# Input projection weights loaded by columns, own places for four x blocks, and more expert copies ahead of the attention

**Profiler page.** The page is one execution under the profiler, slowest core; times in us unless marked ns, Lnnn a source line. Parts: engine busy times, 40 slices in busy tenths (PEclk is TensorE's granted clock), DMA queues, the critical chain, the costliest instruction groups (busy, mean ns, idle before and its releaser), DMA issues.

```text
span 1872.9 us, 30385 instructions; the slowest of 8 cores (1805.5 to 1872.9 us)
## 1 busy us (share of the span) xinstructions
PE 1246.1 (67%) x10480; PEld 731.3 (39%) x10480; DVE 773.3 (41%) x1728; ACT 724.9 (39%) x1026; POOL 330.1 (18%) x374
## 2 busy tenths in 40 slices
PE   2178978848478787777875876875167879878200
PEld 0144545534355465465454532333133334434000
DVE  0155645525323332334253566664422223222477
ACT  1243433322376576576655642342011222212233
POOL 1000000000222222322231210000112223221331
PEclk8588989879688888898978887897588989988655
DMA  9956977964599999999999974499386677776683
GB/s 172 194 119 114 169 139 112 158 93 97 92 148 153 146 153 141 152 146 151 148 167 150 146 131 116 125 174 178 120 294 199 236 236 231 230 257 232 244 260 133
DMA packets 88440, 311.59 MB, mean 166 GB/s; under 512 B 15539, under 2 KB 36224, under 8 KB 83809
## 3 DMA queue, kind: packets, MB, share of 16 engines
q0 software_dynamic: 51744, 223.65, 66.3%
q1 hardware_dynamic: 36550, 86.00, 13.8%
HBM read 490.56 MB, written 101.10 MB: 316 GB/s over the span
## 4 chain that ended last, share of the span: by engine, by line
PE 37%; DMA 31%; DVE 13%; issue 9%; ACT 8%; POOL 1%; DVEq 1%; SPq 0%; ACTq 0%; another core or an unknown queue 0%; POOLq 0%
DMA s_A<-wbscr,s_A 8%; DMA s_A<-cache_v,s_xn 4%; PE pb L531 4%; PE pb L679 4%; DMA s_A<-xp 4%; PE pb L878 3%; DMA vp<-s_W 3%; PE pb L698 3%; PE pb L538 3%; PE pb L905 3%; PE pb L885 3%; PE pb L662 3%; DMA s_W<-cache_k,s_xn 2%; DMA s_W<-h2scr,s_A 2%; PE pb L735 2%
## 5 line engine op out<-in xcount | busy, mean ns | idle before, releaser
L1034 ACT ACTIVATE s_W<-pb,s_cst 128x1024 bf16<-128x1024 f32 (+1 forms) x288 | 304.4, 1066 | 170.6 <-PE pb L662 169.6
L679 PE MATMUL pb<-s_A,s_W 128*128 128x129 bf16 x2176 | 199.4, 239 | 29.6 <-DVE s_W L1424 12.7
L679 PEld LDWEIGHTS pb<-s_A,s_W 128*128 128x128 bf16 x2176 | 140.8, 105 | 101.0 <-issue 97.9
L878 PE MATMUL pb<-s_A,s_W 128*128 128x512 bf16 x384 | 108.6, 434 | 61.5 <-DMA s_A<-wbscr,s_A 60.5
L1748 DVE TENSOR_TENSOR s_W<-s_W,pb 128x512 bf16<-128x512 f32 x48 | 33.0, 688 | 277.3 <-PE pb L885 277.3
L531 PE MATMUL pb<-s_A,s_W 128*128 128x512 bf16 (+2 forms) x568 | 137.5, 400 | 2.9 <-ACT s_W L957 2.9
L662 PE MATMUL pb<-s_A 64*128 64x256 bf16 (+1 forms) x1152 | 122.4, 293 | 2.9 <-issue 2.9
L1453 DVE COPY s_A<-pb 128x1024 bf16<-128x1024 bf16 x64 | 44.2, 690 | 163.1 <-PE pb L698 154.8
L1810 POOL DMA_DIRECT2D wbscr<-w_exp x64 | 33.8, 528 | 388.7 <-ACT s_A L998 174.0
L538 PE MATMUL pb<-s_W,s_A 128*128 128x256 bf16 x768 | 102.1, 294 | 0.0
L1900 POOL DMA_INDIRECT s_A<-wbscr,s_A x48 | 48.2, 1004 | 289.2 <-PE pb L905 235.3
(11 more groups left out here) (331 smaller groups left out, 2166.8 us busy)
## 6 DMA issues: line engine op xcount, KB each, us to landing
wbscr<-w_exp POOLq DMA_DIRECT2D x64, 768.0 KB, 22.8
yscr<-s_W SPq DMA_DIRECT2D x48, 512.0 KB, 4.4
s_A<-xp SPq DMA_DIRECT2D x31, 512.0 KB, 17.5
s_A<-w_ada POOLq DMA_DIRECT2D x12, 1024.0 KB, 19.3
s_xt<-xp SPq DMA_DIRECT2D x17, 512.0 KB, 10.7
yp<-s_A SPq DMA_DIRECT2D x16, 512.0 KB, 5.9
s_A<-w_in POOLq DMA_DIRECT2D x8, 640.0 KB, 60.8
kp<-s_W SPq DMA_DIRECT2D x16, 256.0 KB, 6.3
```

The costliest lines, as they stand in the source:

```text
L679: mm = pe.matmul(acc[:, m * 129:(m + 1) * 129], PT[j % 4][:, m * 2 + pos, qb * 128:(qb + 1) * 128], VS[:, _pblk(u, pos), h, 0:129], start= ...
L878: mm = pe.matmul(bG[i % 2], xT[i % 2][:, dk, :], WST[i % 4][:, dk * 512:(dk + 1) * 512], start=(dk == 0), stop=(dk == 7))
L1034: act.activation(PT[j % 4][:, :, col0:256], ps[:, :, col0:256], AF.Exp, bias=negC, scale=0.125).then_inc(*a_p.inc(j))
```

**Timings so far.**

- time, median of 3 (lowest to highest): 1868.9 us (1865.39 to 1876.83)
- the profiled execution: time; span of its slowest core: 1874.45 us; 1872.9 us
- spans of the eight cores: 1805.5 to 1872.9 us
- busy in the span: PE, DVE, ACT, POOL: 67%, 41%, 39%, 18%
- chain that ended last: PE, DMA, DVE, ACT: 37%, 31%, 13%, 8%
- of it the gathers from cache_v, from cache_k (the longest entries): 4%, 2%
- expert copies: 64, 768 KB each, 22.8 us median from issue to landing
- x blocks to their place in A1; to the two xt buffers: 17.5 us; 10.7 us median
- w_in, 8 row slices of 640 KB: 60.8 us median from issue to landing

**Computes.**

```python
def decoder_layer(x, c, attend, p, lam, lam_init):
    mod = (jax.nn.silu(c) @ p['w_ada'] + p['b_ada'])[:, None, :]
    sh1, sc1, g1, sh2, sc2, g2 = jnp.split(mod, N_MOD, axis=-1)
    h = rmsnorm(x) * (1 + sc1) + sh1
    m, k, v, vs = mix_tokens(h, attend, p, lam, lam_init)
    x = x + g1 * m
    h = rmsnorm(x) * (1 + sc2) + sh2
    x = x + g2 * hier_moe(h, p)
    return x, k, v, vs

def mix_tokens(h, attend, p, lam, lam_init):
    z = h @ p['w_in']                       # 1024 -> 2560 columns: q, k, v, u, vs, 512 each
    q, k, v, u, vs = jnp.split(z, [512, 1024, 1536, 2048], axis=-1)
    ...
    o = attend(q, k, v, lam)                # softmax map 1 - lam * softmax map 2, with a relative bias
    o = rmsnorm(o, p['g_subln']) * (1.0 - lam_init)
    vs = layernorm(vs, p['g_sg_ln'], p['b_sg_ln'])
    sg = u * spatial_gate(vs, p['w_s'], p['b_s'])
    merged = jnp.concatenate([o, sg], axis=-1)
    return merged @ p['w_o'], k, v, vs
```

**Modification.**

- w_in is loaded in five column blocks of 512 (k, layer-norm, v, q, u) with a signal each, in the place of eight row slices; group 0 waits for each block just before its first product with it.
- x blocks 2, 3 and 31 get places of their own (buffers 4, 5, 6) and are loaded earlier; the sample rows (32) go to buffer 1.
- The bias tables come in by a GpSimd load, and the exponentials and products for EB move from before group 0 into it.
- Of the w_ada chunks 4 to 11, chunk 4 is used in group 0, 5 and 6 in group 1, 7 and 8 in group 2, 9 to 11 in group 3.
- Expert copies: groups 1 to 3 two each, group 4 five, groups 5 to 7 six each, four more after the sample rows' hT: 33 ahead of the attention. In the attention one in every 17 units instead of one in 10: 17 in all. The rest follow in the output projection.
- In the sample rows the products are ordered anew, group 7's squares stand behind them, and the page table, idx and most sample constants come earlier.

```diff
+        x4 += [A1[:, c:c + 2048].bitcast(F32).rearrange("p (a c) -> p a c", a=4) for c in (32768, 34816, 47328)]
...
+        ada_a, ada_b = {1: [5], 2: [7], 3: [9]}, {0: [4], 1: [6], 2: [8], 3: [10, 11]}
...
-        xbuf = [i % 4 for i in range(31)] + [0, 1]
+        xbuf = [0, 1, 4, 5] + [i % 4 for i in range(4, 31)] + [6, 1]
...
-            pe.wait_ge(*d_win.end())
             for g in range(8):
                 hT, t0 = hTs[g % 2], 2 * g * 128
                 pe.wait_ge(*banks.gone(('turn', g, 3)))
                 c0 = (g - 1) * 16
+                if g == 0:
+                    pe.wait_ge(*d_win[512].end())
...
-                if g < 4:
-                    ada(4 + 2 * g)
+                for n in ada_a.get(g, []):
+                    ada(n)
...
@@ scalar, vector: the EB work moves from before group 0 to group 0 @@
+                if g == 0:
+                    act.wait_ge(*d_bias.end())
+                    act.wait_ge(*v_set.at('-b31'))
+                    for i in range(5):
...
@@ gpsimd @@
-            for k in range(8):
-                pool.dma_start(out=WIN[:, k, :], in_=w_in[k * 128:(k + 1) * 128, :]).then_inc(*d_win.inc(k))
+            for c0 in (512, 2048, 1024, 0, 1536):
+                pool.dma_start(out=WIN[:, :, c0:c0 + 512], in_=w_in[:, c0:c0 + 512].rearrange("(k p) n -> p k n", p=128)
+                               ).then_inc(*d_win[c0].inc())
+                if c0 == 512:
+                    pool.dma_start(out=su0, in_=biasg).then_inc(*d_bias.inc())
+                    pool.dma_start(out=su1, in_=maskg).then_inc(*d_bias.inc())
...
                 if g:
-                    for _ in range(1 if g < 4 else 2):
+                    for _ in range((1, 1, 1, 1, 2, 3, 3, 3)[g]):
                         expert_copy(*banks.gone(('kTown', g)))
...
                 if g:
-                    for _ in range(1 if g < 4 else 2):
+                    for _ in range(1 if g < 4 else 3):
                         expert_copy(*banks.gone(('q', g, 1)))
...
+            for _ in range(4):
+                expert_copy(*v_hT.at('sample'))
...
-            pool.wait_ge(*banks.ready('lns'))
+            pool.wait_ge(*banks.ready('us'))
             for n in range(7):
                 pages(n)
...
-                if j % 10 == 9:
+                if j % 17 == 16:
                     expert_copy()
...
@@ sync @@
-                if i in (2, 3):
+                if i in (6, 7):
                     sp.wait_ge(*banks.gone(('ada', 2)))
-                if i >= 4:
-                    sp.wait_ge(*v_st.at(('xn', i - 4 if i < 31 else i - 3)))
+                elif i == 31:
+                    sp.wait_ge(*banks.gone(('ada', 11)))
+                elif i >= 4:
+                    sp.wait_ge(*v_st.at(('xn', i - 4 if i < 31 else 29)))
```

More of the change, by code:

```diff
@@ L319, in build_program @@
         Pn = xn[3][:, 256:320]
-        idx = xn[3][:, 320:448].bitcast(I32)
-        ptb = xn[3][:, 768:896].bitcast(I32)
+        idx, ptb = [A1[:, c:c + 128].bitcast(I32) for c in (51584, 51712)]
         ck4 = cache_k.rearrange("(a r) d -> a (r d)", r=4)
@@ L431, in build_program @@
         d_bac = [dsig("b_ada%d_in" % i) for i in range(2)]
-        d_xt = [dsig("x_%d_in" % i) for i in range(4)]
+        d_xt = [dsig("x_%d_in" % i) for i in range(7)]
         d_wach = [dsig("w_ada%d_in" % i) for i in range(4)]
-        d_win = dsig("w_in_in")
+        d_win = {c0: dsig("w_in%d_in" % c0) for c0 in (512, 2048, 1024, 0, 1536)}
         d_stg = [dsig("kv_row%d_stored" % i) for i in range(3)]
@@ L437, in build_program @@
         d_pre = [dsig("expert_copy%d" % i) for i in range(4)]
+        d_bias = dsig("bias_in")
         v_set, a_set = sig("dve_setup"), sig("act_setup")
@@ L572, in tensor @@
                 c0 = (g - 1) * 16
+                if g == 0:
+                    pe.wait_ge(*d_win[512].end())
                 for j in range(2):
                     rows(('k', g, j), hT, 512, j * 128, (j + 1) * 128)
+                if g == 0:
+                    pe.wait_ge(*d_win[2048].end())
                 rows(('ln', g, 0), hT, 2048, 0, 128)
@@ L590, in tensor @@
                 mm.then_inc(*banks.done(('kTown', g)))
+                if g == 0:
+                    pe.wait_ge(*d_win[1024].end())
                 for j in range(4):
@@ L594, in tensor @@
                         squares(('Q', g - 1, j - 2), 128 + (g - 1) * 8 + (j - 2) * 4)
-                if g < 4:
-                    ada(4 + 2 * g)
+                for n in ada_a.get(g, []):
+                    ada(n)
+                if g == 0:
+                    pe.wait_ge(*d_win[0].end())
                 for hh in range(2):
@@ L600, in tensor @@
                 turn(g + 1, 1)
+                if g == 0:
+                    pe.wait_ge(*d_win[1536].end())
                 cols(('u', g, 0), hT, 1536, 0)
@@ L610, in tensor @@
                     mm.then_inc(*banks.done(('sg', g, j)))
[L611 to L616, removed]
+                for n in ada_b.get(g, []):
+                    ada(n)
             hT = hTs[0]
@@ L621, in tensor @@
             rows('ks', hT, 512, 0, 32)
[L622 to L626, removed]
+            rows('lns', hT, 2048, 0, 32)
             rows('vs', hT, 1024, 0, 32)
@@ L636, in tensor @@
                 mm.then_inc(*banks.done(key))
-            rows('lns', hT, 2048, 0, 32)
+            for j in range(4):
+                squares(('K', 7, j), 7 * 16 + j * 4)
+            for hh in range(2):
+                squares(('Q', 7, hh), 128 + 56 + hh * 4)
+            bank = fill('ksT').bitcast(BF16)
+            pe.wait_ge(*banks.gone('ks'))
+            for h in range(4):
+                mm = pe.transpose(bank[:, h * 32:(h + 1) * 32], k16[0:32, h * 128:(h + 1) * 128], idb[0:32, 0:32])
+            mm.then_inc(*banks.done('ksT'))
+            bank = fill('bound')
+            pe.wait_ge(*v_g8.at('most'))
+            pe.transpose(bank[0:2, 0:128], mxq[:, 0:2], idf[:]).then_inc(*banks.done('bound'))
             bank = fill('sgs')
@@ L642, in tensor @@
             mm.then_inc(*banks.done('sgs'))
-            bank = fill('bound')
-            pe.wait_ge(*v_g8.at('most'))
-            pe.transpose(bank[0:2, 0:128], mxq[:, 0:2], idf[:]).then_inc(*banks.done('bound'))
             bank = fill('negC')
@@ L968, in scalar @@
                 norm_blk(0, j)
[L969 to L975, removed]
             act.wait_ge(*v_set.at('lam'))
@@ L1008, in scalar @@
                 norm_blk(g + 1, 2)
+                if g == 0:
+                    act.wait_ge(*d_bias.end())
+                    act.wait_ge(*v_set.at('-b31'))
+                    for i in range(5):
+                        for h in range(4):
+                            col = (i * 4 + h) * 128
+                            e = act.activation(su0[:, col:col + 128], su0[:, col:col + 128], AF.Exp, bias=sml[:, 16 + h:17 + h], scale=1.0)
+                        e.then_inc(*a_set.inc(('eb', i)))
+                    act.wait_ge(*v_set.at('EB'))
                 for hh in range(2):
@@ L1024, in scalar @@
                 e.then_inc(*(banks.out(key) if i else a_row.inc('ks')))
-            ln_squares('lns', 32)
-            ln_root('lns', 32, 0)
+                if key == 'ks':
+                    ln_squares('lns', 32)
+                    ln_root('lns', 32, 0)
             def probs(j):
@@ L1256, in vector @@
             dve.tensor_scalar(sml[:, 16:20], sml[:, 12:16], -1.0, None, ALU.mult).then_inc(*v_set.inc('-b31'))
[L1257 to L1260, removed]
+            dve.tensor_scalar(idx, ptb, 32.0, sm2[:, 0:1], ALU.mult, ALU.add).then_inc(*v_s.inc('idx'))
             dve.tensor_tensor(su4[:, 512:576], lamt[:, 0:64], lamt[:, 64:128], ALU.mult)
@@ L1310, in vector @@
                 norm_blk(g + 1, 1)
-                if g < 4:
-                    ada(4 + 2 * g)
+                for n in ada_a.get(g, []):
+                    ada(n)
                 norm_blk(g + 1, 2)
+                if g == 0:
+                    for i in range(5):
+                        dve.wait_ge(*a_set.at(('eb', i)))
+                        e = dve.tensor_tensor(EB[:, i, :, :], su0[:, i * 512:(i + 1) * 512].rearrange("p (h c) -> p h c", h=4),
+                                          su1[:, i * 128:(i + 1) * 128].rearrange("p (a c) -> p a c", a=1).to_broadcast([128, 4, 128]), ALU.mult)
+                    e.then_inc(*v_set.inc('EB'))
                 norm_blk(g + 1, 3)
@@ L1342, in vector @@
             dve.tensor_copy(k16[0:32, :], banks.ap('ks')[0:32, :]).then_inc(*banks.out('ks'))
-            dve.wait_ge(*banks.ready('ksT'))
-            dve.tensor_copy(SK[:], banks.ap('ksT').bitcast(BF16)[:, 0:128].rearrange("p (h t) -> p h t", h=4)).then_inc(*banks.out('ksT'))
+            ln_sums('lns', 32, 0)
+            squares(('K', 7, 0))
+            squares(('K', 7, 1))
             for s in range(4):
+                if s == 2:
+                    dve.wait_ge(*d_stg[2].at(29))
+                    ln_rows('lns', 32, 0, vln)
```

(65 more changed lines are left out.)

**Predicted.** The prediction took DMA to bound the start, late projection and attention. Gains of 25, 15, 10 and 20 us less a 25 us charge gave 45 us, from 1868.9 to about 1824; it predicted 1826 us, range 1795 to 1858.

**Outcome.** New time over old: 0.9884, so faster.

The changed kernel takes 1853.24 us (median of 20 runs, 1834.9 to 1880.0), beside it the kernel before 1873.45 us (median of 20): a ratio of 0.9884, 95% interval 0.9854 to 0.9913. It is 1.2 per cent faster, half of what was forecast. The profiled execution took 1840.36 us and its slowest core spans 1838.8 us.

A forecast was written before the change was run, and what follows sets the result against it.

The forecast's parts named there:

- The start and the early loads: Start and projection: own places for x blocks 2 and 3 and weights by column blocks save 25 us of 50 seemingly open.
- block 31 loaded early: Late projection: the 26.62 us load of x block 31 leaves the DMA-bound chain, which holds a 29.89 us store; 15 us saved.
- early row numbers: End of the sample rows: row numbers ready early let the first cache gather, issued at 487.39 us, go sooner; 10 us saved.
- The charge for 11 more copies ahead of the attention: From 400 to 500 us: copies need 58 us of DMA, about 62 us is free; later stores and first gathers cost 25 us.
- the strongest way to a slower kernel: Groups 5 to 7 lose 15 us each to slow stores, late copies delay gathers; 1890 us; chance 0.08 of over 1% slower.
- The attention: Attention, DMA share 1.02: losing 12 of 29 copies frees 64 us of DMA, of which 20 us on the chain counts.

**Why the prediction was wrong.**

The forecast was 45 us less, 2.4 per cent; the medians differ by 20 us, 1.2 per cent by the ratio. The direction was right, and the price of the extra copies was wrong by a factor of three. It hid a large gain.

**The main cause.** The change is two changes with opposite effects. Everything but the dealing of the expert copies is worth 3.4 per cent: with the copies dealt as before (22 ahead of the attention, 29 in it) the changed kernel took 1787.88 us beside 1848.55 us of the kernel before, ratio 0.9657. The dealing alone, put into the kernel before, costs 1.1 per cent: 1871.7 us, ratio 1.0108. Together they measured 0.9884 (each ratio is to the kernel before on the same chip), where the two alone would multiply to 0.976, so the halves get in each other's way. The 11 extra copies put the first score product at 501.1 us instead of 419.6, and the 12 fewer in the attention shorten it only from 627.8 to 590.6 us. So the dealing takes 81.5 us and gives 37.

**The start and the early loads: right in kind, a little small.** I counted 25 us for x blocks 2 and 3 in places of their own and weights by columns, 15 us for block 31 loaded early, 10 us for early row numbers: 50 us. With the copies as before the first score product came 485.8 - 419.6 = 66 us earlier, 33.6 of them at the first projection product already (102.1 to 68.5). The last projection product came 54.6 us earlier (459.4 to 404.8), so 21 us were won within the projection and 11.6 us behind it. What each of these parts brings by itself was not tried.

**The charge for 11 more copies ahead of the attention: the step that failed.** I charged 25 us: a copy at 5.3 us of the DMA engines makes 58 us, and some 62 us of free DMA time between 400 and 500 us would take most of it. Measured: 81.5 us, 55 for the seven in the groups and 26.5 for the four behind the sample rows. Two terms of the charge were wrong.

First, the price of a copy. I took the 149 GB/s of the attention, where gathers and copies are mixed. Copies back to back came every 7.9 us, 786 KB in 7.9 us, 100 GB/s written; where they were nearly alone it was 102 GB/s at a DMA share of 0.93, which is 7.2 us of the engines for each. 11 of them make 79 us and not 58. The Trainium skill says, in HBM Reference, Specifications (TRN2), that the effective HBM bandwidth is about 358 GB/s per core with both cores of a pair streaming. A copy reads 1.57 MB and writes 0.79 MB; moved in 7.9 us that is, by our own estimate, 299 GB/s, 83 per cent of that figure. No run here separates that limit from another one, such as the engines' handling of this copy.

Second, the free time was spent twice. I let 33 us of the copies vanish in DMA time that was free in the kernel before. The other half of the change uses up that free time. Core 5 from 250 us to its first score product, in this order: the kernel before, the same with the new dealing alone, the changed kernel with the copies dealt as before, the changed kernel (stretch, its length, busy us of PE, PEld, DVE, ACT, POOL, PEclk, DMA share, GB/s):

```profile
250.00:495.60 245.60, 161.67 (x1187) 101.23 (x1187) 111.61 (x298) 66.77 (x126) 14.96 (x24) 0.82 0.62 106
250.00:552.20 302.20, 162.94 (x1179) 101.29 (x1177) 109.80 (x296) 66.89 (x126) 20.79 (x35) 0.74 0.78 115
250.00:418.00 168.00, 138.60 (x1060) 88.84 (x1059) 96.45 (x259) 59.95 (x115) 15.03 (x23) 0.90 0.83 135
250.00:495.30 245.30, 142.88 (x1069) 90.42 (x1067) 97.14 (x260) 59.84 (x115) 21.39 (x35) 0.79 0.89 127
```

Length times one minus the share gives the free DMA time. It falls from 93 to 66 us when the copies join the kernel before: they fill 27 us, near the 33 I had counted. In the version with the early loads it falls from 29 to 27 us: there is nothing left to fill. By this estimate the delays should be 79 us less 27 and less 2, or 52 and 77 us; on this core the delays are 57 and 77 us, as medians of the eight cores 64 and 81.5 us. So the price of a copy accounts for some 20 us of the error, and the free time that the other half had already taken for most of the rest.

**The form of the delay.** I had named, as the strongest way to a slower kernel, four outstanding copies that hold each row store near 30 us while three staging buffers serve four stores a group. The stores are indeed where it shows: ScalarE waits 64 us for them and not 11, the two stores in the chain take 42 and 44 us, and a small mask load takes 41 us. But the depth is not the reason. With at most two copies outstanding, the waits for stores were 61 us and the first score product stood at 500.4 us. Nor is it the late mask load, which heads the chain just ahead of the attention: loaded earlier into a place of its own it moved the first score product by 6 us, and the ratio was 0.9897 beside 0.9884.

What the trace shows in its place is a great difference in the size of the packets. With two copies outstanding, in a stretch of 31.7 us (core 5), the copies' queue moved 3.15 MB in 192 packets and held the 16 engines for 92.4 per cent of the time, 2.4 us a packet on average; the stores' queue moved 0.61 MB in 316 packets and held them for 6.3 per cent, 0.1 us a packet. The Trainium skill says in DMA: Bandwidth & Descriptors, Queues, rings and completion order, that an engine goes round between the queues it has work for, a packet at a time. The trace agrees in kind: packets of both queues passed in the same stretch. If the engines take turns in this way, a store of 256 KB in packets of some 2 KB waits many times for a large one, however few copies are outstanding. That fits the waits that stayed; it was not tested, as no run changed the size of the packets.

**The attention: right in kind, half the size.** I counted 20 us for 12 copies fewer. Measured, 37 us (627.8 to 590.6) in the new version and 49 us (633.0 to 584.3) in the old. The attention's part of the chain of the kernel before held five gathers of 25 to 47 us from issue to landing, and I took too little of them. PE did more in the changed kernel: in the stretch from 700 to 900 us it was busy 163.4 us (core 2) where it was 155.1 (core 5), at a DMA share of 0.86 and not 1.02.

**The sum.** 66 - 81.5 + 42 (37 by the copies, 5 by the rest of the change) makes 26.5 us at the last value product (1122.3 to 1094.7, 27.6 measured), and 20 us of it are left in the median time. The stage behind it, output projection and router, varied by more than 10 us between runs of all versions, and nothing is built on it here.

**What to carry to other kernels.**

Before background copies are moved into a stretch with free DMA time, ask what that stretch waits for: if the same change removes the wait, the free time goes with it, and should not be spent a second time. Price a copy by its own back-to-back pace and not by the bytes a second of a mixed stretch, and compare what one costs in either place; here 6 to 7.4 us ahead of the attention (64 and 81.5 us for 11) and 3 to 4 us inside it (37 and 49 us for 12). Why it is less there was not tried; that other engines are the limit for part of the time is a guess. When a change has two halves, run each alone: the one that the chain blames (a 41 us mask load) was innocent.

**What the runs showed of the hardware.**

- A copy of expert weights from f32 to bf16 within HBM (768 KB written) came every 7.9 us beside row stores, and where copies were nearly alone they wrote 102 GB/s at a DMA share of 0.93, 7.2 us of the DMA engines for each. Halving the number outstanding did not shorten the stores' waits (61 us beside 64).
- A DMA share near 1 is no measure of bytes: it stood at 1.02 with 149 GB/s in the attention of the kernel before and at 0.96 with 112 GB/s where copies led in the changed one. Of a copy the GB/s count what it writes: with two copies outstanding, four of them stand with 3.15 MB in a stretch of 31.7 us, though they read twice that.
- A small load or store beside a burst of copies can take many times as long as without it. Row stores in the chain took 24 to 30 us with four copies a group and 42 to 44 us with six, where the fastest of all took 2 us; the load of a 32 KB mask took 7.7 us without copies right ahead of it and 23 to 41 us behind four. With at most two copies outstanding single stores still took up to 50 us.
